# Where the moving operands begin in SBUF: from byte 0 modulo 128 to bytes 32, 64 and 96

## What was changed

Five unused tiles are declared (32 bytes each in a partition ahead of mid, y and h, and 416 ahead of the weights), and the tile for the lambda vectors becomes a view of z_sb, which frees 2048 bytes. With it mid_hi and mid_lo begin at byte 32 modulo 128, y_hi and y_lo at 64, h_hi and h_lo at 96, the weights and all behind them at the residue that they had. cum moves to 96 and wend to 0. No instruction is added or removed.

```diff
         mid = sb("mid", [P, 2, S])
         attm = sb("attm", [P, 2, S])
         pos_i = sb("pos_i", [P, S], I32)
+        sb("gap_mid", [P, 8])
         mid_hi = sb("mid_hi", [P, 2, S], F32R)
         mid_lo = sb("mid_lo", [P, 2, S], F32R)
+        sb("gap_y", [P, 8])
         y_hi = sb("y_hi", [P, 512], F32R)
         y_lo = sb("y_lo", [P, 512], F32R)
+        sb("gap_h", [P, 8])
         h_hi = sb("h_hi", [P, KT, S], F32R)
         h_lo = sb("h_lo", [P, KT, S], F32R)
         cum = sb("cum", [P, 8])
         wend = sb("wend", [P, 4])
+        sb("gap_w", [P, 104])
         w_hi = sb("w_hi", [P, PART_DOWN + 1, D], F32R)
         w_lo = sb("w_lo", [P, PART_DOWN + 1, D], F32R)
         const = sb("const", [P, table_dram.shape[1]])
         ada_bias = pcol[:, 2:4, :].rearrange("p n c -> p (n c)")
-        lam_in = sb("lam_in", [P, DEPTH, 4, 64])
+        lam_in = z_sb[:, :, :].rearrange("p l (n c) -> p l n c", n=4)
         lam_tmp = sb("lam_tmp", [P, DEPTH, 2, 64])
```

## The program it belongs to

```python
# first stack, 2 layers
proj = rms_norm(h, attn_norm[i]) @ w_in[i]
y_da, y_ssd, y_gla = ...            # three mixers: attention, state space, gated linear
h = h + concat([y_da, y_ssd, y_gla]) @ w_out[i]
f = rms_norm(h, ffn_norm[i])
h = h + (silu(f @ w_ffn_gate[i]) * (f @ w_ffn_up[i])) @ w_ffn_down[i]     # width 2816
h = h + sigmoid(h @ ple_w_gate[i]) * (p[i] @ ple_w_proj[i])
# second stack, 4 layers: stick-breaking, block, sliding-window, stick-breaking attention
x = x + g1 * (attention(modulate(rms_norm(x))) @ w_out)
x = x + g2 * swiglu(modulate(rms_norm(x)), w_gate, w_up, w_down)
```

## Where the time went without the edit

| | |
|---|---|
| median of 3 runs | 2239.13 us (2238.23 to 2242.41) |
| profiled execution, its own time | 2245.8 us |
| its span in the trace | 2244.0 us |
| TensorE matmul busy | 2139.9 us (95%), 17278 instructions |
| VectorE busy | 1565.3 us (70%) |
| ScalarE busy | 1161.0 us (52%) |
| share of the last chain | PE 82%, DVE 8%, ACT 5% |
| mean granted TensorE clock | 0.986 |
| HBM read | 433.82 MB, 194 GB/s over the span |

### Profiler output for the unedited kernel

The page is one execution under the profiler, slowest core; times in us unless marked ns, Lnnn a source line. Parts: engine busy times, 40 slices in busy tenths (PEclk is TensorE's granted clock), DMA queues, the critical chain, the costliest instruction groups (busy, mean ns, idle before and its releaser), DMA issues.

```text
span 2244.0 us, 44682 instructions
## 1 busy us (share of the span) xinstructions
PE 2139.9 (95%) x17278; PEld 2032.7 (91%) x17278; DVE 1565.3 (70%) x2508; ACT 1161.0 (52%) x2163; POOL 0.2 (0%) x4
## 2 busy tenths in 40 slices
PE   7899999999999999998999999999898999998999
PEld 6788899987889999897999887999787999898999
DVE  6586788756857887666887666788677885665554
ACT  4455554545455455565454545455465545665443
POOL 0000000000000000000000000000000000000000
PEclk9999999999999999999999999999999999999999
DMA  5554599845445998543999443899434996543665
GB/s 151 133 155 142 167 306 307 253 114 130 135 132 190 311 305 247 150 128 96 309 307 283 130 141 105 274 307 303 109 104 147 312 307 200 153 119 101 187 181 149
DMA packets 546489, 436.49 MB, mean 195 GB/s; under 512 B 27680, under 2 KB 472264, under 8 KB 546248
## 3 DMA queue, kind: packets, MB, share of 16 engines
q1 hardware_dynamic: 545208, 433.16, 63.8%
q10 hardware_dynamic: 1168, 1.77, 0.2%
HBM read 433.82 MB, written 1.05 MB: 194 GB/s over the span
## 4 chain that ended last, share of the span: by engine, by line
PE 82%; DVE 8%; ACT 5%; issue 1%; DMA 1%; DVEq 1%; SPq 1%; ACTq 0%
PE bank L718 13%; PE bank L719 13%; PE bank L720 13%; PE acc L718 8%; PE acc L719 7%; PE acc L720 7%; PE bank L936 2%; PE bank L1258 2%; ACT w_hi L1389 1%; DVE w_lo L1931 1%; PE bank L946 1%; PE bank L787 1%; PE bank L788 1%; PE bank L791 1%; PE bank L728 1%
## 5 line engine op out<-in xcount | busy, mean ns | idle before, releaser
L1389 ACT ACTIVATE w_hi<-wslot 128x1024 fp32r<-128x1024 f32 x606 | 628.0, 1055 | 504.3 <-PE acc L720 218.8
L718 PE MATMUL bank<-h_hi,w_hi 128*128 128x256 f32 x2784 | 791.6, 284 | 16.3 <-DVE w_lo L1922 7.6
L720 PE MATMUL bank<-h_hi,w_lo 128*128 128x256 f32 x2784 | 777.6, 279 | 0.0
L719 PE MATMUL bank<-h_lo,w_hi 128*128 128x256 f32 x2784 | 777.6, 279 | 0.0
L1931 DVE TENSOR_TENSOR w_lo<-wslot,w_hi 128x1024 fp32r<-128x1024 f32 x412 | 493.1, 1220 | 193.6 <-ACT w_hi L1389 193.1
L718 PEld LDWEIGHTS bank<-h_hi,w_hi 128*128 128x128 f32 x2784 | 529.9, 190 | 31.6 <-DVE w_lo L1922 13.4
L719 PEld LDWEIGHTS bank<-h_lo,w_hi 128*128 128x128 f32 x2784 | 524.5, 188 | 2.2 <-issue 1.7
L720 PEld LDWEIGHTS bank<-h_hi,w_lo 128*128 128x128 f32 x2784 | 523.9, 188 | 0.0
L718 PE MATMUL acc<-mid_hi,w_hi 128*128 128x256 f32 x1120 | 319.4, 285 | 7.3 <-DVE mid_lo L2467 4.0
L719 PE MATMUL acc<-mid_lo,w_hi 128*128 128x256 f32 x1120 | 313.8, 280 | 0.0
L720 PE MATMUL acc<-mid_hi,w_lo 128*128 128x256 f32 x1120 | 313.8, 280 | 0.0
(11 more groups left out here) (293 smaller groups left out, 3030.4 us busy)
## 6 DMA issues: line engine op xcount, KB each, us to landing
wslot<-in_ada_w_dram SPq DMA_DIRECT2D x192, 512.0 KB, 5.9
wslot<-in_ffn_w_gate_dram SPq DMA_DIRECT2D x88, 512.0 KB, 4.9
wslot<-in_ffn_w_up_dram SPq DMA_DIRECT2D x88, 512.0 KB, 5.5
wslot<-in_ffn_w_down_dram SPq DMA_DIRECT2D x88, 512.0 KB, 4.1
wslot<-in_w_in_dram SPq DMA_DIRECT2D x72, 512.0 KB, 5.3
wslot<-in_sb_w_in_dram SPq DMA_DIRECT2D x48, 512.0 KB, 5.0
wslot<-in_w_ffn_gate_dram SPq DMA_DIRECT2D x44, 512.0 KB, 5.0
wslot<-in_w_ffn_up_dram SPq DMA_DIRECT2D x44, 512.0 KB, 5.5
```

The source lines that it names most:

```text
L718: pe.matmul(dst, w_hi[:, w, cols], hi, start=start, stop=False, skip_group_check=True)
L719: pe.matmul(dst, w_hi[:, w, cols], lo, start=False, stop=False, skip_group_check=True)
L720: return pe.matmul(dst, w_lo[:, w, cols], hi, start=False, stop=stop, skip_group_check=True)
L1389: return act.activation(dst, src, ACT.Copy)
```

## Measured

New time over old: 1.0098, so slower.

With the new layout the kernel took 2260.42 us (median of 4, 2259.73 to 2261.24) against 2238.68 us (2234.03 to 2242.41) of the kernel before: ratio 1.0098, 95% interval 1.0079 to 1.0118. It is slower by 21.7 us, about 1%. The profiled executions took 2259.88 us and 2245.8 us, so the two traces differ by less than the medians do: 2258.1 against 2244.0 us of span.

What follows compares the result with a forecast made beforehand. The prediction took TensorE's product spacing to bound the kernel where the large products run. It added no term: 2239 us minus a little, giving 2237 us, between 2212 and 2246.

Steps and rivals of the forecast that it cites:

- TensorE sets the time in the large products: In stretches of large products, TensorE is busy for all 100.00 us with 863 products, 116 ns each; their spacing counts.
- the spacing doesn't depend on where an operand begins: Large products on TensorE: streaming from byte 64 is no dearer than from 0 (118 ns each), so no term added.
- the 291 ns of y_lo, against 279 of h_lo, came from stretches with waits: Mean product durations in the profile: y_lo, at the same byte 0, shows 291 ns because its stretches include waits.
- The tail to the fast side: Large products: if the 10 ns beyond 107 were partly clashing reads, at most 130 us back, a quarter 32; faster 0.33.
- The rival on the slow side: Large products: bytes 32 and 96 begin inside a wider memory line, one to two cycles more each, 2245 to 2250 us; slower 0.18.
- 12,900 products: Count of large products (three times 2784, 1120, 384 and 128); one cycle of 0.42 ns each is worth 5.4 us, 0.24%.

## Afterwards

### Why the change made the kernel slower, and why the prediction missed it

**The cause.** The kernel is bound by the pace at which TensorE starts its large products, each of which streams one 128x256 operand while the next 128x128 weights load. Which paces occur depends on the distance, here told modulo 128 bytes, between the first bytes of the two. Before, every distance was 64, which has two paces, 113.4 and 117.8 ns; 43% of the units of 24 products ran in the fast one. The change made the distances 32 for the activations h (116.9 ns), 96 for the feed-forward products mid and where the weights stream (118.3 and 118.2), and 0 for the attention output y (119.6). Over some 14,000 products that is 20.1 us in the two profiled executions, beside 21.7 between the medians. The rest of the starts, waits and the low clock among them, came out 6 us shorter, not longer, and the mean granted clock is the same (0.986 and 0.987). With the activations put back alone the kernel took 2239.7 us.

Both operands at 0, or both at 64, gave 2294.0 and 2293.8 us, with nearly every product 120.0 ns after the last: neither place is dear in itself, the two together are. The distance modulo 128 gives the paces, but not the whole time: with activations at 64 and weights at 0 it is 64 as well, and the kernel took 2260.4 us, because the fast pace was taken in 8% of the units (a mean spacing of 117.4 ns over all large products, against 116.0 before).

**That TensorE sets the time in the large products** was right: full stretches at full clock before and after, 863 and 856 products in 100 us.

**That the spacing doesn't depend on where an operand begins** was the step that failed. The forecast compared a V projection that streams the weights from byte 64 (118 ns) with products that stream activations from byte 0 (116 ns as an average over a stretch), and took the likeness for proof. Both had the same distance modulo 128, so the comparison could not tell. The two measures also hid the two paces: 118 was one slow unit, 116 a mixture of 113.4 and 117.8. The question for a layout is how the two reads of one moment lie to each other, and the rows at hand held one distance only.

**That the 291 ns of y_lo, against 279 of h_lo, came from stretches with waits** was right in that it has nothing to do with the layout. 34 of its 384 products took 415 to 420 ns, in stretches where the granted clock was at its lower level of 1.2 GHz for most of the time (mean 0.53 from 1038.5 to 1044 us); the others average 278 ns. At the full clock y had the shortest spacing of the three activations, 115.3 ns.

**The tail to the fast side** was drawn from the 10 ns by which a product exceeds the 107 ns of its 256 columns. Some of that is indeed a matter of layout, 113.4 against 120.0 ns, but the change went the wrong way, and gave away the fast pace instead of taking it up.

**The rival on the slow side**, that bytes 32 and 96 begin inside a wider memory line, had the direction and a size of one to two cycles a product, 2245 to 2250 us. The measured mean is 20.1 us over some 14,000 products, 1.4 ns or 3.4 cycles at 2.4 GHz, above its price. (The forecast counted 12,900 products; its own terms give 13,248, which changes a cycle's worth from 5.4 to 5.5 us.) Its reason was wrong as well: with all large operands at byte 0, or all at byte 64, and none at 32 or 96, the kernel took 2294 us, and y at byte 64 lost most per product in the changed one, at distance 0. h at byte 96 alone cost 5 us.

The Trainium skill, in "TensorE: Matmul & The Clock Gate" (Step-by-step: what each phase is for), says that the two reads have ports of their own and that loading the next weights takes no read bandwidth from the running product. Here moving the weights alone by 64 bytes, from distance 64 to 0, changed the time from 2239.7 to 2294.0 us; the measurement decides: the pace depends on where the two operands lie to each other. Whether it is read bandwidth that they share, no run shows.

**What stays open.** With the activations at 64 and the weights at 0 the fast pace is rare. Taken modulo 256 the distance is 64 there, where the kernel before has 192. The layout with mid at byte 32 and y at 64 put h at 64 modulo 256 too, and in it h took the fast pace in 5% of its units. So the distance may count modulo 256 and not 128, but no kernel with just that difference was run. Only the distances 0, 32, 64, 192 and 224 modulo 256 were tried. Nor is it shown what chooses a pace after a pause, or what inside SBUF or TensorE makes the distance matter; a clash of the two reads fits, but is only argued.

### What to carry to other kernels

Where TensorE streams 256 columns between weight loads and sits at 100%, the first bytes of the streaming and the stationary operand are worth up to 2.4% here. Of what was tried, a streaming operand 192 bytes on from the stationary one modulo 256 was best (2239.7 us), 64 bytes on no better than the changed kernel (2260.4), and the same residue worst (2294). Judge such a change by the starts of the products, 24 apart, in several units, because mean durations and a single pair of starts hide it. Don't price one group of products alone: moving h by itself made mid faster, as a unit without a pause begins with what the one before leaves it. And compare whole addresses: an operand that keeps its residue modulo 128 may still have moved.

### What the runs showed of the hardware

- Pace in the second half of a unit of 24 products, by the distance of the first bytes modulo 128. 0: 120.0 ns in nearly every unit. 64: 113.3 or 117.8 ns. 32: 116.7 ns in most units of h, in a repeating pattern of spacings, and 117.8 in 54 of 378 (the changed kernel). 96: 118.2 ns in most, up to 118.8 in others.
- With the roles exchanged (weights stream, activations stand) the same distance shows the same pace: 118.2 ns at 96, and 119.6, unit starts included, at 0.
- At distance 64 the pace is carried from one unit to the next (in the kernel before fast after fast 124 of 124, slow after slow 249 of 251) and can change at a pause, where 129 of 221 units began fast; with the activations at 64 and the weights at 0 it was 30 of 221.
- Two profiled executions with the same distances took 2245.8 us (the kernel before) and 2233.5 us (the activations put back). The large products' mean spacing, 116.05 and 115.66 ns, makes 5.5 us of the 12.3 between them. The granted clock was at its lower level for 65.7 and 46.5 us of the two, which may be a good part of the rest; that is argued, not shown.
